# At most two weight blocks under way at once from block 116 on, in an eight-core decoder step

## The chip, the cores and the metric
One Trainium2 chip, all 8 NeuronCores, one launch. The metric is the device time in microseconds of the slowest core, as the median over the runs.

## What is computed
One inference step of a conditioned decoder of two layers (DEPTH = 2), width 1024, for a prompt of 512 tokens and for 8 samples of 4 tokens each. Layer 0 mixes with a convolution and a pooling branch, layer 1 with a chunked spatial gate; each is followed by a squared-ReLU MLP with a hidden width of 4096. The stretch that matters here is the MLP of layer 1, its gate and the final norm:

```python
        x = x + gt1 * out
        h = rmsnorm(x, g_ffn[l]) * (1 + sc2) + sh2
        f = jnp.square(jax.nn.relu(h @ w_ffn1[l])) @ w_ffn2[l]
        x = x + gt2 * f
    return rmsnorm(x, g_final), ...
```

The gate gt2 is itself a product, silu(c) @ w_ada, so its weights (1024 x 1024 for each gate, shift or scale) have to be read too. All weights are float32.

## The kernel before
Each core holds 128 token rows (four cores the prompt, four the samples), and every core reads all weights: `stream` is a list of 134 blocks of 1 MB ([128, 2048] float32), in the order in which they are used. Blocks are loaded into a ring of 11 slots (`raw`, RING = 11). SP issues all of them. Ahead of block n it waits until block n-11 has been used (`slot_free`, line 369): for a block of a projection that is the second half of its low part (`parts_ready`), for a block that only TensorE reads it is `block_used`. Every transfer is split over the core's 16 DMA engines, and each engine adds 1 to the slot's semaphore `raw_full` when its sixteenth has landed; `raw_landed(eng, n)` waits until all 16 have done so for block n.

A projection block is used in three steps. ScalarE rounds each half (128 x 1024) of it to `w_hi` (line 809), VectorE makes the remainder `w_lo` (line 1028), and TensorE multiplies the activations by both (line 606, 12 matmuls of 128x512 for a block). Blocks of the kind "ada" and "late" are read by TensorE straight from `raw` (lines 529 and 558).

The end of the stream is this. Blocks 99 to 130 are the 32 blocks of the MLP of layer 1: ffn1 and ffn2 in pieces of four blocks each, `ffn1` quarter 0 and 1, `ffn2` quarter 0, `ffn1` 2, `ffn2` 1, `ffn1` 3, `ffn2` 2 and 3. So block 116 is the second block of `ffn2` quarter 1, and block 130 the last of the MLP. Blocks 131, 132 and 133 ("late") are what is left of the weights of the gate gt2 of layer 1. Block 133 is loaded in two halves by two transfers, issued one right after the other (line 406); the second one has a semaphore of its own, `late_second`. TensorE works through `late_ada` (line 558) in the order of the blocks, spreads the first half of the gate over the rows (line 568), waits for the second half of block 133, and does the same for the second half. VectorE adds the bias to the gate (line 1167), multiplies (1173), adds to x (1138), and the final norm and two stores end the kernel (SP's is at line 408).

Nothing else is issued by SP between block 22 and the last store, so what waits at SP holds up only the blocks behind it and, at the very end, the store of the first half of y.

Of the kernel before, what the change touches and what calls it, by code (L numbers as in the profile page):

```python
# [68 lines left out]
ROWS = 2 * P  # L69
RING = 11  # L70
AHEAD = 3
HALVES = 4

DVE_TILES = AT - 2
# [168 lines left out]
def decoder_step(nc, I, O):  # L243
    ctx = ExitStack()
    with ctx:
        def sb(name, shape, dt=F32, where=ctx):
            return where.enter_context(nc.sbuf_tensor(name, shape, dt))
# [4 lines left out]
        raw = sb("raw", [P, RING, BLOCK])  # L252
        w_hi = sb("w_hi", [P, HALVES, D], F32R)
        w_lo = sb("w_lo", [P, HALVES, D], F32R)
        x = sb("x", [P, D])
# [96 lines left out]
        def raw_landed(eng, n):  # L352
            eng.wait_ge(raw_full[n % RING], 16 * (n // RING + 1))

        def parts_ready(eng, s, half):
            eng.wait_ge(lo_ready, 2 * s + half + 1)
# [9 lines left out]
        @block.sync  # L366
        def _(sp):
            def slot_free(n):

                before = n - RING  # L370
                if before < 0:
                    return
                if ORDER[before] in SPLIT_OF and ORDER[before][0] not in ("in_ab", "in_pool"):
                    parts_ready(sp, SPLIT_OF[ORDER[before]], 1)
                else:
                    sp.wait_ge(block_used, before + 1)

            def stream(lo, hi):
                for n in range(lo, hi):
                    slot_free(n)  # L380
                    sp.dma_start(raw[:, n % RING, :], I["stream"][n, :, 0:BLOCK]).then_inc(raw_full[n % RING], 16)  # L381

            sp.dma_start(early[:, :], I["early"]).then_inc(early_loaded, 16)
            stream(0, 1)
            sp.dma_start(x[:, :], I["x"]).then_inc(x_loaded, 16)
            stream(1, 2)
            sp.dma_start(x_halo[:, :], I["x_halo"]).then_inc(halo_loaded, 16)
            stream(2, RING)

            sp.dma_start(slot[:, :], I["slot"]).then_inc(slot_loaded, 16)  # L390
            sp.wait_ge(zeroed, 2)
            sp.dma_start(hist[0:LOADED, :], I["hist"]).then_inc(hist_loaded, 16)
            stream(RING, RING + 3)
            for g in range(GROUPS):
                sp.dma_start(gate_bias[32 * g:32 * g + COND, :, :], I["gate_bias"][g]).then_inc(bias_loaded, 16)
            sp.dma_start(w_pool[:, :, :], I["w_pool"]).then_inc(pool_w_loaded, 16)
            sp.dma_start(rows[:, :, :], I["rows"]).then_inc(rows_loaded, 16)
            stream(RING + 3, 2 * RING)
            sp.dma_start(ws_t[:, :, :], I["ws_t"]).then_inc(ws_loaded, 16)
            stream(2 * RING, len(ORDER) - 1)  # L400

            n = len(ORDER) - 1
            slot_free(n)
            for half, landed in enumerate((raw_full[n % RING], late_second)):
                cols = slice(half * D, (half + 1) * D)
                sp.dma_start(raw[:, n % RING, cols], I["stream"][n, :, cols]).then_inc(landed, 16)
            sp.wait_ge(out_ready[0], 1)
            sp.dma_start(O["y"][:, FIRST], xn[:, FIRST]).then_inc(y_stored, 16)
            sp.wait_ge(y_stored, 16 * 2)
            sp.wait_ge(state_stored, 16 * 3)  # L410
            sp.wait_ge(v_stored, 16)
# [75 lines left out]
        def _(pe):  # L487
# [107 lines left out]
            def product(name, out, k0, act, first, last, signal=True):  # L595
# [3 lines left out]
                for half in range(2):  # L599
                    parts_ready(pe, s, half)  # L600
                    n = (2 * s + half) % HALVES
                    w = (w_hi[:, n, :], w_lo[:, n, :])
# [194 lines left out]
        def _(act):  # L797
# [3 lines left out]
            def half_hi(name, half):  # L801
                n, s = BLOCK_OF[name], SPLIT_OF[name]
                if s >= 2 and half == 0:

                    act.wait_ge(half_used, s - 1)
                elif s >= 2:
                    act.wait_ge(block_used, SPLITS[s - 2] + 1)
                raw_landed(act, n)
                sc.activation(w_hi[:, (2 * s + half) % HALVES, :], raw[:, n % RING, half * D:(half + 1) * D], ACT.Copy)\  # L809
                  .then_inc(hi_ready, 1)  # L810

            def weights_hi(name):
                for half in range(2):
                    half_hi(name, half)
# [40 lines left out]
            def copy_out(dst, name, signal=None):  # L855
                full(act, name)
                sc.activation(dst, wide(at(name)), ACT.Copy).then_inc(freed(name), 1)

            def ffn_hi(layer, lo, hi):

                for name in ffn_order(layer)[lo:hi]:
                    weights_hi(name)
# [9 lines left out]
            def ffn(layer):  # L872
                order = ffn_order(layer)
                behind = transposed_behind(order)
                for n in range(len(order)):
                    if n in behind:
                        q = behind[n]
                        psum_pieces_hi(h_hi if q == QUARTERS - 1 else ft_hi, [("ft", layer, q, b) for b in range(2)])
                    name, _, q, c = order[n]
                    if name == "ffn1" and c == 3:  # L880
                        f = ("f", layer, q)
                        full(act, f)
                        if layer or q >= 2:

                            before = (layer, q - 2) if q >= 2 else (layer - 1, q + 2)
                            act.wait_ge(psum_full["T1"], FULL_OF[("ft", *before, 1)])
                        elif q == 0:

                            act.wait_ge(state_stored, 16 * 3)
                        sc.activation(r[:, q % 2, :], wide(at(f)), ACT.Relu).then_inc(relu_ready, 1)  # L890
                        act.wait_ge(relu_ready, layer * QUARTERS + q + 1)
                        act.sem_inc(freed(f), 1)
                        sc.activation(r[:, q % 2, :], r[:, q % 2, :], ACT.Square).then_inc(square_ready, 1)
                    if n + AHEAD < len(order):
                        weights_hi(order[n + AHEAD])

# [69 lines left out]
            copy_out(gates[:, 1, :], ("gate", 0, GT2))  # L966
            ffn_hi(0, 2, AHEAD)
            ffn(0)
# [21 lines left out]
            half_hi(("ffn1", 1, 0, 0), 1)  # L990
            ffn_hi(1, 1, AHEAD)
            ffn(1)
# [26 lines left out]
        def _(dve):  # L1019
# [3 lines left out]
            def half_lo(name, half):  # L1023

                n, s = BLOCK_OF[name], SPLIT_OF[name]
                dve.wait_ge(hi_ready, 2 * s + half + 1)
                buf = (2 * s + half) % HALVES
                dv.tensor_tensor(w_lo[:, buf, :], raw[:, n % RING, half * D:(half + 1) * D],  # L1028
                                 w_hi[:, buf, :].bitcast(F32), ALU.subtract).then_inc(lo_ready, 1)

            def weights_lo(name):
                for half in range(2):
                    half_lo(name, half)
# [95 lines left out]
            def psum_pieces_lo(lo, hi, names):  # L1129
                for b, name in enumerate(names):  # L1130
                    k = slice(4 * b, 4 * b + 4)
                    piece(lo[:, k, :].rearrange("p k t -> p (k t)"), at(name)[:, 0, :],
                          hi[:, k, :].rearrange("p k t -> p (k t)"), name)
                    dve.wait_ge(piece_lo, PIECE_OF[name] + 1)
                    dve.sem_inc(freed(name), 1)
# [54 lines left out]
            def ffn(layer):  # L1190
                order = ffn_order(layer)
                behind = transposed_behind(order)
                for n in range(len(order)):
                    if n in behind:
                        q = behind[n]
                        lo, hi = (h_lo, h_hi) if q == QUARTERS - 1 else (ft_lo, ft_hi)
                        psum_pieces_lo(lo, hi, [("ft", layer, q, b) for b in range(2)])
                    if n + AHEAD < len(order):
                        weights_lo(order[n + AHEAD])
                    if layer == 0 and n == 0:  # L1200
# [336 lines left out]
```

## Time and profile before
| | us |
|---|---|
| median of 2 runs | 450.74 |
| lowest, highest | 449.78, 451.71 |
| the profiled execution, its own time | 451.8 |
| span of its slowest core (core 2) | 450.3 |
| spans of the other seven cores | 447.5 to 449.3 |

The profile is of core 2. Its own time, 451.8 us, is 1.5 us more than the span from the first to the last instruction, and 1.1 us more than the median of the two runs. Times inside the trace count from the start of the span.

### The profile page before, as it was taken

To read this page: it belongs to the slowest core of one execution; us is meant where nothing else is said; L and a number is where in the kernel's file an instruction comes from. 1 tells how busy PE (TensorE), PEld (TensorE's weight loads), DVE (VectorE), ACT (ScalarE), POOL (GpSimd) and SP (SyncE) were. 2 spreads that over 40 slices of the span, in tenths; PEclk is the share of its full clock that TensorE was granted. 3 is DMA by queue.
4 is the path that set the end of the run, shared out by engine and by line. 5 is a ranking of instruction groups with operands and counts; after the bars stand their busy time and mean duration, and the time that the engine had idled before them with its cause. 6 is when DMAs were issued, how large, how long until landed. Compare 5 with 4: busy or idle time off the path is not lost.

```text
span 450.3 us, 7195 instructions; the slowest of 8 cores (447.5 to 450.3 us)
## 1 busy us (share of the span) xinstructions
PE 369.4 (82%) x2321; PEld 269.4 (60%) x2321; DVE 297.0 (66%) x413; ACT 242.6 (54%) x300; POOL 34.4 (8%) x90
## 2 busy tenths in 40 slices
PE   1474999987775999989899986957938999999892
PEld 0132679854434677868676454845627878788671
DVE  0426668774526888788695545756758789787854
ACT  1104472763405778777773335516425987877742
POOL 8630007400000000000000000000000000000000
PEclk9985899999956999999999768969966999999996
DMA  7999999999999999999999999999999999999961
GB/s 191 323 335 319 341 333 336 339 311 330 336 338 329 336 334 342 330 336 340 333 340 330 333 329 341 338 341 334 328 342 333 338 334 344 330 336 341 328 209 48
DMA packets 20845, 144.18 MB, mean 320 GB/s; under 512 B 2381, under 2 KB 2637, under 8 KB 3785
## 3 DMA queue, kind: packets, MB, share of 16 engines
q1 hardware_dynamic: 20442, 142.82, 95.1%
q0 software_dynamic: 224, 0.66, 0.4%
q8 instruction: 19, 0.31, 0.3%
q10 hardware_dynamic: 144, 0.26, 0.2%
q14 instruction: 16, 0.13, 0.1%
HBM read 142.54 MB, written 1.18 MB: 319 GB/s over the span
## 4 chain that ended last, share of the span: by engine, by line
DMA 52%; PE 29%; DVE 10%; issue 4%; ACT 3%; SPq 2%; DVEq 0%; ACTq 0%
DMA raw<-in_stream 52%; PE psum L606 17%; DVE w_lo L1028 5%; PE psum L697 3%; PE psum L529 3%; ACT w_hi L809 2%; PE psum L504 1%; PE psum L621 1%; SPq L381 1%; PE psum L779 1%; PE psum L516 1%; DVE h L1115 1%; DVE h L1110 1%; DVE h_lo L1122 0%; PE psum L558 0%
## 5 line engine op out<-in xcount | busy, mean ns | idle before, releaser
L1028 DVE TENSOR_TENSOR w_lo<-raw,w_hi 128x1024 fp32r<-128x1024 f32 x172 | 203.1, 1222 | 64.2 <-ACT w_hi L809 60.0
L809 ACT ACTIVATE w_hi<-raw 128x1024 fp32r<-128x1024 f32 x172 | 174.6, 1053 | 102.2 <-DMA raw<-in_stream 78.5
L606 PE MATMUL psum<-w_hi,h_hi 128*128 128x512 f32 x248 | 103.7, 418 | 32.6 <-DVE w_lo L1028 32.4
L606 PE MATMUL psum<-w_lo,h_hi 128*128 128x512 f32 x248 | 100.5, 405 | 0.0
L606 PE MATMUL psum<-w_hi,h_lo 128*128 128x512 f32 x248 | 100.3, 404 | 0.0
L606 PEld LDWEIGHTS psum<-w_hi,h_hi 128*128 128x128 f32 x248 | 49.0, 198 | 52.3 <-issue 42.5
L529 PE MATMUL psum<-raw,cT 128*32 128x256 f32 x720 | 55.1, 449 | 28.0 <-DMA raw<-in_stream 28.0
L529 PEld LDWEIGHTS psum<-raw,cT 128*32 128x32 f32 x720 | 24.0, 123 | 55.7 <-issue 47.5
L606 PEld LDWEIGHTS psum<-w_hi,h_lo 128*128 128x128 f32 x248 | 48.8, 197 | 11.1
L606 PEld LDWEIGHTS psum<-w_lo,h_hi 128*128 128x128 f32 x248 | 49.2, 198 | 9.5
L606 PE MATMUL psum<-w_hi,ft_hi 128*128 128x512 f32 x96 | 38.9, 405 | 6.0 <-DVE w_lo L1028 5.7
L606 PE MATMUL psum<-w_lo,ft_hi 128*128 128x512 f32 x96 | 38.0, 396 | 0.0
L606 PE MATMUL psum<-w_hi,ft_lo 128*128 128x512 f32 x96 | 38.0, 396 | 0.0
L606 PEld LDWEIGHTS psum<-w_hi,ft_hi 128*128 128x128 f32 x96 | 18.1, 188 | 13.8 <-issue 9.9
L471 POOL TENSOR_SCALAR gates<-ident,early 128x128 f32<-128x128 f32 x31 | 19.3, 636 | 25.8 <-PE psum L697 25.6
L843 ACT ACTIVATE h_hi<-h 128x512 fp32r<-128x512 f32 x10 | 6.3, 627 | 27.5 <-DVEq L1118 26.7
L606 PEld LDWEIGHTS psum<-w_hi,ft_lo 128*128 128x128 f32 x96 | 18.1, 188 | 4.4
L606 PEld LDWEIGHTS psum<-w_lo,ft_hi 128*128 128x128 f32 x96 | 18.1, 188 | 3.9
L1275 DVE SCALAR_TENSOR_TENSOR acc<-a_ext,early,acc 128x128 f32<-128x128 f32 x60 | 18.1, 374 | 0.5 <-DVE slot L1284 0.3
L484 POOL DMA_DIRECT2D out_v<-v x1 | 0.5, 518 | 214.5 <-DVE v L1346 214.5
L1077 DVE STREAM_TRANSPOSE mod_t<-psum 128x256 f32<-128x256 f32 x8 | 3.6, 447 | 13.9 <-PE psum L529 13.9
L697 PE MATMUL psum<-a_ext,diag 128*128 128x128 f32 x62 | 12.1, 276 | 0.3 <-ACT diag L870 0.3
(137 smaller groups left out, 273.4 us busy)
## 6 DMA issues: line engine op xcount, KB each, us to landing
raw<-in_stream SPq DMA_DIRECT2D x133, 1024.0 KB, 29.7
raw<-in_stream SPq DMA_DIRECT2D x2, 512.0 KB, 29.5
x<-in_x SPq DMA_DIRECT2D x1, 512.0 KB, 9.1
ws_t<-in_ws_t SPq DMA_DIRECT2D x1, 512.0 KB, 26.4
w_pool<-in_w_pool SPq DMA_DIRECT2D x1, 256.0 KB, 24.3
out_y<-xn SPq DMA_DIRECT2D x1, 256.0 KB, 2.5
out_y<-xn ACTq DMA_DIRECT2D x1, 256.0 KB, 2.9
slot<-in_slot SPq DMA_DIRECT2D x1, 197.0 KB, 33.8
```

The source lines that it names most:

```text
L381: sp.dma_start(raw[:, n % RING, :], I["stream"][n, :, 0:BLOCK]).then_inc(raw_full[n % RING], 16)
L471: g.tensor_scalar(pool_diag[:, tap % POOL_DIAGS, :], ident, vec[:, w:w + 1], None, ALU.mult)\
L504: mm = nc.tensor.transpose(out[0:ap.shape[1], 0, i * rows_in:(i + 1) * rows_in], ap, ident[0:rows_in, 0:rows_in])
L516: mm = nc.tensor.matmul(out[:, b, :], ones[:, :], rows[:, i, b * BANK:(b + 1) * BANK], start=True, stop=True)
L529: mm = nc.tensor.matmul(out[32 * grp:32 * grp + 32, 0, 0:GW], cT[:, k, :], raw[:, n % RING, src:src + GW], start=(k == 0), stop=(k == KT - ...
L606: mm = nc.tensor.matmul(out[:, b, :], act[a][:, k0 + kk, :], w[c][:, piece * BANK:(piece + 1) * BANK], start=(first and kk == 0 and i == 0 ...
L621: mm = nc.tensor.matmul(out[32 * grp:32 * grp + 32, 0:parts * P], h_halo[:, k0 + kk, :], w[:, kk, grp], start=(first and kk == 0), stop=(l ...
L697: mm = nc.tensor.matmul(conv[:, bank, 0:P], matrix[:, tap % n, :], a_ext[:, tile, first:first + P], start=(tap == 0), stop=(tap == TAPS - ...
L809: sc.activation(w_hi[:, (2 * s + half) % HALVES, :], raw[:, n % RING, half * D:(half + 1) * D], ACT.Copy)\
L843: sc.activation(dst, src, ACT.Copy).then_inc(piece_hi, 1)
L1028: dv.tensor_tensor(w_lo[:, buf, :], raw[:, n % RING, half * D:(half + 1) * D], w_hi[:, buf, :].bitcast(F32), ALU.subtract).then_inc(lo_rea ...
L1275: dv.scalar_tensor_tensor(acc[:, j, :], src, w, acc[:, j, :], ALU.mult, ALU.add)\
```

## The change
Ahead of each block from 116 on, SP first waits until the block issued two before it has landed whole, and then, as before, until its slot in the ring is free. So when block n is issued, block n-1 is the only other one that can still be under way. For block 133 the wait stands once, ahead of its two halves. Nothing else changes: the blocks, their order, their slots, and the program of every other engine stay as they are.

```diff
@@ -69,6 +69,8 @@
 ROWS = 2 * P
 RING = 11
 AHEAD = 3
+
+THIN_FROM, UNDER_WAY = 116, 2
 HALVES = 4
 
@@ -370,6 +372,9 @@
                 before = n - RING
                 if before < 0:
                     return
+                if n >= THIN_FROM:
+
+                    raw_landed(sp, n - UNDER_WAY)
                 if ORDER[before] in SPLIT_OF and ORDER[before][0] not in ("in_ab", "in_pool"):
                     parts_ready(sp, SPLIT_OF[ORDER[before]], 1)
                 else:
```

These are the last transfers in SP's program before the change, with what each waits for:

```order
L381 DMA raw<-in_stream 128x2048 [waits lo_ready] x23
L406 DMA raw<-in_stream 128x1024 [waits lo_ready]
L406 DMA raw<-in_stream 128x1024
L408 DMA out_y<-xn 128x512 [waits out_ready0]
```

And these after it, from block 131 on (blocks 116 to 130 read the same, each with the semaphore of its own slot; lines 386, 411 and 413 are lines 381, 406 and 408 of before):

```order
L386 DMA raw<-in_stream 128x2048 [waits raw_full8,lo_ready]
L386 DMA raw<-in_stream 128x2048 [waits raw_full9,lo_ready]
L411 DMA raw<-in_stream 128x1024 [waits raw_full10,lo_ready]
L411 DMA raw<-in_stream 128x1024
L413 DMA out_y<-xn 128x512 [waits out_ready0]
```

No instruction has moved; seventeen single-block transfers and the first half of block 133 have one wait more.

## Rows read from the trace of the kernel before

**Rows 1.** The page: span, busy time, and the chain that ended last, by engine
```profile
span 450.3 us, 7195 instructions; the slowest of 8 cores (447.5 to 450.3 us)
PE 369.4 (82%) x2321; PEld 269.4 (60%) x2321; DVE 297.0 (66%) x413; ACT 242.6 (54%) x300; POOL 34.4 (8%) x90
DMA 52%; PE 29%; DVE 10%; issue 4%; ACT 3%; SPq 2%; DVEq 0%; ACTq 0%
```

**Rows 2.** Busy time by stretch: PE, PEld, DVE, ACT, POOL, granted clock, DMA share, GB/s
```profile
382.00:391.00 9.00, 9.00 (x45) 7.48 (x43) 8.23 (x8) 7.66 (x9) 0.00 (x0) 1.00 1.00 332
391.00:400.00 9.00, 8.85 (x39) 6.84 (x38) 7.17 (x7) 7.57 (x8) 0.00 (x0) 1.00 0.99 332
400.00:410.00 10.00, 10.00 (x50) 8.33 (x49) 8.25 (x8) 7.71 (x9) 0.00 (x0) 1.00 1.01 338
410.00:420.00 10.00, 9.15 (x44) 7.13 (x43) 6.89 (x7) 7.07 (x8) 0.00 (x0) 1.00 1.00 333
420.00:430.00 10.00, 9.06 (x40) 7.10 (x39) 8.48 (x9) 7.19 (x10) 0.00 (x0) 1.00 1.00 326
430.00:437.70 7.70, 7.49 (x36) 5.48 (x38) 4.72 (x4) 3.58 (x5) 0.00 (x0) 1.00 0.60 214
```

**Rows 3.** Waits, 391 to 434 us: engine, line, what it waited for, times, longest
```profile
ACT w_hi L809 <- DMA raw<-in_stream: 9.1, 9, 1.5
PE psum L606 <- DVE w_lo L1028: 1.8, 2, 0.9
```

**Rows 4.** The same view, 339 to 391 us
```profile
ACT w_hi L809 <- PE psum L606: 10.4, 24, 2.3
```

**Rows 5.** Issue of block 114, then 116 (last start, us), and time to landing
```profile
L381 SPq DMA_DIRECT2D raw<-in_stream x1: 327/327/327, 352.6 to 352.6; - x1
DMA to landing us min/median/max: 27.1/27.1/27.1
...
L381 SPq DMA_DIRECT2D raw<-in_stream x1: 328/328/328, 359.5 to 359.5; - x1
DMA to landing us min/median/max: 26.5/26.5/26.5
```

**Rows 6.** Chain that ended last, end: start, us, what (block 130 first)
```profile
399.67 32.42 DMA raw<-in_stream
432.18 1.07 ACT w_hi L809
433.34 1.24 DVE w_lo L1028
434.57 0.14 issue
434.71 3.01 PE psum L606 x12
437.72 1.93 PE psum L558 x64
439.74 0.30 DVE gate_rows L1167
```

**Rows 7.** DMA share in tenths and GB/s, 430 to 450 us, slices of 0.5 us
```profile
DMA  9798986754321020000000000000000000039930
GB/s 295 287 385 303 328 270 246 295 221 172 156 115 82 41 90 25 25 25 25 0 0 0 0 0 0 0 0 0 0 0 0 0 0 0 0 147 385 381 135 0
```

**Rows 8.** Issue and landing of the two halves of block 133
```profile
L406 SPq DMA_DIRECT2D raw<-in_stream x2: 2396/2878/3360, 408.5 to 411.0; - x2
DMA to landing us min/median/max: 28.9/29.5/30.1
```

**Rows 9.** DMA issues, page: KB each, median us from issue to landing
```profile
raw<-in_stream SPq DMA_DIRECT2D x133, 1024.0 KB, 29.7
out_y<-xn SPq DMA_DIRECT2D x1, 256.0 KB, 2.5
out_y<-xn ACTq DMA_DIRECT2D x1, 256.0 KB, 2.9
early<-in_early SPq DMA_DIRECT2D x1, 130.5 KB, 3.2
```

**Rows 10.** Timeline of the end: start us, us, engine, line, idle before
```profile
440.61 0.65 PE L558 MATMUL psum<-raw,cT 128*32 128x128 f32 x16
441.67 0.29 DVE L1167 TENSOR_TENSOR gate_rows<-psum,gate_rows 128x128 f32<-128x128 f32 x1 [0.17 <-DVE xn L1173]
```

## Prediction
> **What bounds the kernel now.** Start with the page. No compute engine is full: TensorE is busy 82% of the span, VectorE 66%, ScalarE 54%, and over half of the chain that ended last (52%) is transfers of the stream [rows 1]. So read next the busy time by stretch, in the part that the change can touch. From 382 us to 430 us the DMA share stands at 0.99 to 1.01 and moves 326 to 338 GB/s [rows 2]: a block of 1.049 MB takes 1.049 / 0.334 = 3.14 us. TensorE is almost full too: from 391 to 437.7 us it lacks 0.15 + 0 + 0.85 + 0.94 + 0.21 = 2.15 us, all at a granted clock of 1.00 [rows 2]. The waits of that stretch say who is late: ScalarE waits for blocks nine times, 9.1 us in total, at most 1.5 us; TensorE waits 1.8 us for the low parts [rows 3]. Before it, from 339 to 391 us, the same ScalarE line waits for TensorE instead, 10.4 us [rows 4]. So the end of the kernel is set by the landing of the blocks, with a second bound (TensorE) only 2.15 us behind it. That number matters: however much better the transfers become from block 116 on, the projections cannot end more than about 2.15 us earlier.
>
> The two issues show how deep the queue is. Block 114 is issued at 352.6 us and lands 27.1 us later, at 379.7; block 116 is issued at 359.5 us and lands at 386.0 [rows 5]. 26.5 / 3.14 is 8.4 blocks under way. The chain then shows what follows the last block of the MLP, number 130: issued at 399.67, landed after 32.42 us at 432.1, then ScalarE, VectorE, 3.01 us of matmuls, and the products with the late blocks until 439.7 [rows 6].
>
> The last view is the DMA share at the end. If the 16 DMA engines were in step, the share would fall from 1 to 0 at once. It falls slowly instead, from 0.9 at 431 us through 0.5 at 434.5 to a last trickle at 439.5 [rows 7]; the last half block, issued at 411.0, lands 28.9 us later, at 439.9 [rows 8]. The bytes after 430 us are the sum of the GB/s figures up to 439.5 (3386) times 0.5 us, 1.69 MB; at 334 GB/s they would have been through at 435.1 us. So a mean engine is about 4.8 us ahead of the slowest, and a block counts as landed only by the slowest. The rate of a single engine can be read here too: 334 / 16 = 20.9 GB/s in the full stretch [rows 2], and 25 GB/s when only a trickle is left [rows 7]. An engine's part of a block (65.5 KB) so takes 3.14 us in company and 2.62 us nearly alone.
>
> **What the change does, step by step.** It adds one wait to 18 issues. Behind the waiting instruction stand only the later blocks and the last store, so nobody but the stream is held. The waits themselves cost SP nothing that counts.
>
> *The start.* Block 116, issued at 359.5 us now, is issued when 114 has landed, 379.7 us: 20 us later [rows 5]. What hides this is the queue: at 379.7 the slowest engine still has all of block 115 to do (3.14 us, until 382.9). The mean engine, 4.8 us ahead, would have finished 115 at about 378 and stands still until the first bytes of 116 come. This idle time is not lost on the landing, since the slowest engine never stands still. Cost 0. If the others' pause lets the slowest run at 2.62 in place of 3.14 us a block, it gains 0.5 us for each of one or two blocks; I take -0.3.
>
> *The steady state.* With two under way, block n lands a fixed time F plus its transfer T after block n-2, unless the transfers are back to back anyhow. Two blocks in F + T, so there is no gap as long as F + T is under 2 x 3.14 = 6.28 us. F loaded is not in the trace. The nearest rows are small transfers: stores of 256 KB land in 2.5 and 2.9 us, a load of 130.5 KB in 3.2 us [rows 9]. Less their own transfer at 25 GB/s an engine (0.66 and 0.33 us) F is 1.8 to 2.9 us. With T from 2.62 to 3.14 that makes 4.4 to 6.0 us, under 6.28: no gap on average, with 0.3 to 1.9 us in hand.
>
> That rest is all the slack that an engine now has against the slowest. Before, one engine's hiccup was absorbed by a queue of 8 blocks. Its price lies between nothing and, if every block paid its own scatter, the drift of 4.8 us over 134 blocks taken as a random walk, 4.8 / 11.6 = 0.41 us a block, times the 15 blocks 116 to 130: 6.2 us. I choose near the lower end, 0.05 us a block or 0.8 us, because the slack in hand exceeds 0.41 us over most of its range. Block 130 so lands 0.8 - 0.3 = 0.5 us later, and the projections end 0.5 us later, at 438.2.
>
> *The tail.* Here the change takes something away. Now the last 7.8 us (432.1 to 439.9) bring three blocks to the slowest engine [rows 6, 8], 2.6 us each, since its companions have finished. In step, three blocks take 9.4 us: 1.6 us more. The second half of block 133 then lands at 439.9 + 0.5 + 1.6 = 442.0. Now its products start at 440.61, 0.7 us after it has landed [rows 10], so they start 1.4 us later than now, and everything behind them (gate rows at 441.67, now [rows 10], products, norm, store) shifts by as much.
>
> *The sum.* The 0.5 us at block 130 is inside these 1.4 us. 451.8 + 1.4 = 453.2 us against the profile's own time. That execution is 1.1 us over the median of the runs, so in terms of the median it is 450.74 + 1.4 = 452.1; core 2, the slowest, has the longest scatter to lose, the others end 1 us and more before it, and I take off 0.1: 452.0 us, +0.3%.
>
> **Rivals.**
> *A, the slow engine is helped.* If what stretches a part of a block from 2.62 to 3.14 us is the load of the other engines, an engine that waits gives its share to the one that is behind, and all 16 end together. The balanced end was 435.1 in place of 439.9; less a scatter of 1 us and the pause at the start, the blocks land 1 to 3 us earlier, and TensorE's 2.15 us cap the gain. For it: the 25 GB/s of the lone engine. Against it: it is seen only where the neighbour cores are ending as well. Time 448.6 to 450.9, about 449.8. The Trainium skill (HBM Reference, section Specifications (TRN2)) says that two cores share the bandwidth of one memory stack and that one alone gets more; the 25 against 20.9 GB/s agrees with it, and both cores of a pair do the same thing at the same time here, so it supports this rival only in part.
> *B, two are too few (slower).* If F under load is larger than the small transfers on a nearly idle queue show, each block costs (F + T) / 2. It decides at F + T = 6.28; at 7.28 each of 18 blocks takes 0.5 us more, 9 us in all, which is 2%: 460 us. A milder form, F + T = 6.8, costs 0.26 x 18 = 4.7 us, plus 1 us of tail: 456.4. For it: F is measured in the first and last microseconds only. Against it: F would have to be over 3.1 to 3.7 us to cost anything, and 4.1 to 4.7 us for the 2%, where the largest of three rows gives 2.9. The Trainium skill (HBM Reference, section Latency) gives 0.2 us for an access and 2 us at high load; by that alone 1.8 us would be added to F, an estimate of 3.6 to 4.7 us from that page, and this rival would hold. No row here shows a small transfer under load.
> *C, the wait does nothing*, because block n-2 has landed by the time that the slot is free. The rows exclude it: block 116 would be issued 20 us before block 114 lands [rows 5].
>
> **How the numbers follow.** The forecast (+0.3 to +3 us against the median) has 0.55; A has 0.25; B in its mild form (up to +9 us) 0.14, in its strong form 0.04; 0.02 is left for a gain beyond TensorE's cap, which no row supports. A measurement of this kernel tells about 2% from no change; 2% is 9 us. So faster 0.02, same 0.94, slower 0.04. The range goes from 449.2, most of A, to 456.2, the mild form of B; the forecast's own range is 451.0 to 453.7.
>
> **What would show it.** Right: in the changed profile, the median time to landing of blocks 116 to 133 falls from some 30 us to 5 to 6.5 us; the DMA share from 385 to 430 us stays at 0.9 or more with 320 GB/s or more; at the end it falls within 1 to 2 us instead of 9; block 130 lands within 1 us of 432.1. For A: GB/s as before at a lower DMA share, ScalarE's waits for blocks under 9.1 us, TensorE without gaps after 391 us. For B: GB/s under 310 after 385 us, and ScalarE waiting over 14 us. Wrong altogether would be a change ahead of block 114, where the two kernels are the same.

## The result: 1.6% slower

The changed kernel takes 458.24 us in the median of 11 runs, the kernel before 451.58 us in 10 runs of the same group. The ratio is 1.0159 with an interval of 1.0125 to 1.0193. Some executions of any kernel fall into a slower state and take some per cent longer, two of the ten of the kernel before among them, and every ratio here leaves these out. The medians differ by 6.7 us, and by the ratio the change costs 7.2 us, where 1.3 us had been forecast; 458.24 us is outside the range (449.2 to 456.2). By the 2% bound it counts as no change; by its interval it is clearly slower.

### The profile after

The profiled execution took 457.9 us, again with core 2 as the slowest. First the page, whose lines answer to [rows 1] and [rows 9]: span, chain by engine, issues with KB and median us to landing.

```profile
span 455.8 us, 7213 instructions; the slowest of 8 cores (452.2 to 455.8 us)
DMA 62%; PE 22%; DVE 7%; issue 3%; ACT 2%; SPq 2%; DVEq 0%; ACTq 0%
raw<-in_stream SPq DMA_DIRECT2D x133, 1024.0 KB, 28.5
raw<-in_stream SPq DMA_DIRECT2D x2, 512.0 KB, 7.3
```

The stream's share of the chain is up from 52% to 62%. Next the busy time by stretch, which answers to [rows 2] (PE, PEld, DVE, ACT, POOL, granted clock, DMA share, GB/s).

```profile
391.00:400.00 9.00, 8.85 (x39) 6.85 (x38) 7.08 (x6) 5.98 (x7) 0.00 (x0) 1.00 0.95 297
400.00:410.00 10.00, 9.04 (x43) 6.98 (x42) 6.77 (x6) 6.65 (x8) 0.00 (x0) 1.00 0.97 289
410.00:420.00 10.00, 8.79 (x43) 6.92 (x41) 7.35 (x8) 7.98 (x8) 0.00 (x0) 1.00 0.97 313
420.00:430.00 10.00, 8.91 (x39) 6.61 (x36) 8.65 (x10) 7.00 (x8) 0.00 (x0) 1.00 0.93 309
```

The last two columns matter most. The rate is 289 to 313 GB/s where it was 326 to 338. The DMA share hardly tells: 0.93 to 0.97 in place of 0.99 to 1.01. Over one and the same stretch, 386 to 420 us, the two kernels compare like this (before, then after):

```profile
386.00:420.00 34.00, 33.00 (x150) 26.36 (x150) 26.94 (x24) 26.59 (x28) 0.00 (x0) 1.00 0.99 333
```

```profile
386.00:420.00 34.00, 31.67 (x143) 24.79 (x141) 25.22 (x23) 24.99 (x26) 0.00 (x0) 1.00 0.97 297
```

A block of 1.049 MB takes 3.15 us before and 3.53 us after. Divided by share and 16 engines, a busy engine moves 21.0 GB/s before and 19.1 GB/s after. So most of what is lost is not a gap in which the engines stand idle; while they count as busy, they are slower.

The waits say who pays. First what SP waits for from 359 to 440 us, then the waits of the engines from 391 to 440 us (total us, times, longest), which answer to [rows 3]:

```profile
SPq L355 <- DMA raw<-in_stream: 75.2, 18, 24.2
```

```profile
ACT w_hi L814 <- DMA raw<-in_stream: 13.3, 12, 2.2
PE psum L611 <- DVE w_lo L1033: 3.8, 7, 1.2
```

All 18 new waits hold, the first for 24.2 us. ScalarE waits for blocks 13.3 us where it waited 9.1 (the prediction's sign for its rival B was over 14), and 320 GB/s or more, its own sign of being right, was not reached. The issues themselves, from 385 to 435 us (blocks 118 to 132), show the round trip from issue to landing:

```profile
L386 SPq DMA_DIRECT2D raw<-in_stream x15: 327/328/328, 385.5 to 434.1; - x15
DMA to landing us min/median/max: 6.2/6.8/8.0
```

Block 130 is issued at 427.6 us and lands at 434.0, where it landed at 432.1 before [rows 6]:

```profile
L386 SPq DMA_DIRECT2D raw<-in_stream x1: 327/327/327, 427.6 to 427.6; - x1
DMA to landing us min/median/max: 6.4/6.4/6.4
```

And the chain that ended last has a form that was not there before, with one link for every second block (start, us, what):

```profile
354.48 27.11 DMA raw<-in_stream
381.72 6.98 DMA raw<-in_stream
388.82 7.01 DMA raw<-in_stream
395.94 6.58 DMA raw<-in_stream
...
417.86 6.46 DMA raw<-in_stream
424.44 6.25 DMA raw<-in_stream
430.81 6.83 DMA raw<-in_stream
437.76 0.33 SPq L411
438.09 0.05 issue
438.14 7.78 DMA raw<-in_stream
445.92 0.14 issue
446.06 1.09 PE psum L563 x16
```

Landing, next issue, landing: from 354 us until block 133 lands, the chain is the stream and the issues between alone. The eight links from 381.7 to 437.7 us bring 16 blocks, 3.5 us a block. The second half of block 133 lands at 438.14 + 7.78 = 445.9 us in place of 439.9 [rows 8], 6.0 us later. From there to the end the two kernels take nearly the same, 9.9 us (of a span of 455.8) and 10.4 (of 450.3). The end of the stream, in slices of 0.5 us from 430 to 450 us, answers to [rows 7]:

```profile
DMA  9999978989999999998459898931000000000000
GB/s 360 344 360 410 328 213 213 311 360 377 360 360 213 279 344 295 377 410 205 90 156 270 262 361 369 393 148 74 33 25 25 0 0 0 0 0 0 0 0 0
```

The share stays high until 443 us, and the last bytes come by 445.5, where the fall took 9 us before: the engines are in step, as was intended. But from 439.5 to 440.5 us there is a hole (90 and 156 GB/s), between the landing of block 131, the issue of block 133, and the first of its data.

### The profile page after: what moved, and what is told of

Same layout as the page of the kernel before. It is cut to its first block, busy times and chain, and to the rows that moved or that the text cites. A ratio compares the mean times of both kernels' runs of the same rounds, so it can differ in the third digit from the quotient of the medians.

```text
span 455.8 us, 7213 instructions; the slowest of 8 cores (452.2 to 455.8 us)
## 1 busy us (share of the span) xinstructions
PE 369.6 (81%) x2321; PEld 270.3 (59%) x2321; DVE 297.1 (65%) x413; ACT 242.6 (53%) x300; POOL 34.5 (8%) x90
## 4 chain that ended last, share of the span: by engine, by line
DMA 62%; PE 22%; DVE 7%; issue 3%; ACT 2%; SPq 2%; DVEq 0%; ACTq 0%
DMA raw<-in_stream 62%; PE psum L611 11%; DVE w_lo L1033 3%; PE psum L702 3%; PE psum L534 3%; SPq L386 2%; ACT w_hi L814 1%; PE psum L626 1%; PE psum L548 1%; PE psum L784 1%; DVE h_lo L1127 1%; PE psum L521 0%; DVE h L1243 0%; DVE h L1120 0%; DVE h L1115 0%
## 5 line engine op out<-in xcount | busy, mean ns | idle before, releaser
L611 PE MATMUL psum<-w_hi,h_hi 128*128 128x512 f32 x248 | 105.1, 424 | 37.4 <-DVE w_lo L1033 37.4
L611 PE MATMUL psum<-w_lo,h_hi 128*128 128x512 f32 x248 | 101.9, 411 | 0.0
L534 PE MATMUL psum<-raw,cT 128*32 128x256 f32 x720 | 52.0, 431 | 27.7 <-DMA raw<-in_stream 27.7
L476 POOL TENSOR_SCALAR gates<-ident,early 128x128 f32<-128x128 f32 x31 | 19.2, 635 | 24.3 <-PE psum L702 24.2
L702 PE MATMUL psum<-a_ext,gates 128*128 128x128 f32 x62 | 12.3, 279 | 0.0
```

Source lines behind the costliest of these rows:

```text
L476: g.tensor_scalar(pool_diag[:, tap % POOL_DIAGS, :], ident, vec[:, w:w + 1], None, ALU.mult)\
L534: mm = nc.tensor.matmul(out[32 * grp:32 * grp + 32, 0, 0:GW], cT[:, k, :], raw[:, n % RING, src:src + GW], start=(k == 0), stop=(k == KT - ...
L611: mm = nc.tensor.matmul(out[:, b, :], act[a][:, k0 + kk, :], w[c][:, piece * BANK:(piece + 1) * BANK], start=(first and kk == 0 and i == 0 ...
L702: mm = nc.tensor.matmul(conv[:, bank, 0:P], matrix[:, tap % n, :], a_ext[:, tile, first:first + P], start=(tap == 0), stop=(tap == TAPS - ...
```

## The experiments

Three theories stood against each other. T1: a round trip with too little in hand; when a block is issued, the engines have one block left, and that is not enough. T2: the engines held in step pay for the slowest of 16 at every block, whatever the limit. T3: being in step is a gain that something else hides. A fourth, T4, came later: 2 MB under way are too little, however they are refilled. The groups ran on different chips (the kernel before took 445.4 to 451.9 us), so each kernel is compared with the kernel before of its own group. The rates in GB/s come from traces of different chips and are the weaker measure: with two under way, the slowest cores of three groups moved 297, 290 and 302 GB/s from 386 to 420 us.

### Three under way

```diff
-THIN_FROM, UNDER_WAY = 116, 2
+THIN_FROM, UNDER_WAY = 116, 3
```

> At most three under way from block 116 on, otherwise as the changed kernel. Theory T1 (the wait costs a gap, because a block lands 6.8 us in the median after its issue when two are under way, and two blocks in 6.9 us is 3.45 us a block against 3.14): with three, three blocks in about 7 us would be 2.3 us, faster than the 3.14 us that the memory gives, so no gap: time to landing 9 to 9.8 us, GB/s after 385 us back at 325 or more, block 130 lands by 432, median of the run within 2 us of the kernel before, about 452. Theory T2 (engines held in step pay the slowest of 16 at each block, whatever the latency): most of the loss stays, since three blocks hold them almost as closely as two: about 455 to 457. Theory T3 (engines in step share better, a gain that the gap hides in the changed kernel): faster than before by 1 to 2 us, 449.5 to 450.5.

Measured: 444.77 us against 445.39, ratio 0.9985 (0.9969 to 1.0002). Busy time by stretch, then time to landing after 379 us:

```profile
386.00:420.00 34.00, 33.74 (x154) 27.04 (x153) 28.51 (x27) 28.34 (x31) 0.00 (x0) 1.00 0.99 340
```

```profile
DMA to landing us min/median/max: 7.0/9.2/9.8
```

One more block removes the whole loss; the median of 9.2 us is three blocks of 3.07 us. At the end of the stream, in slices of 0.5 us from 430 us on, the share falls as steeply as with two, so the engines are in step here too:

```profile
DMA  9741000000000000000001995000000000000000
```

T2 falls: being in step costs the stream nothing. T3 gets next to nothing, 0.6 us, but this run can't show all that it might be worth. Its chain from 390 us to the end of the products is TensorE, not the stream, and ScalarE waits for blocks only 2.3 us:

```profile
389.75 11.33 PE psum L611 x48
401.95 11.09 PE psum L611 x48
...
419.64 11.16 PE psum L611 x48
430.80 1.93 PE psum L563 x64
```

### One under way

```diff
-THIN_FROM, UNDER_WAY = 116, 2
+THIN_FROM, UNDER_WAY = 116, 1
```

> Only one block under way from block 116 on. This measures the issue to landing time with nothing of the core's own stream beside it. T1: the fixed part F is 3.5 to 4.2 us and the transfer 2.6, so each block takes 6.1 to 6.8 us; 18 blocks cost 18 x (6.1 to 6.8 less 3.14) = 53 to 66 us, less the 3 to 5 us by which the tail and TensorE were late anyway: 500 to 517 us. If F were the 1.8 to 2.9 us of the small transfers (my prediction), a block would take 4.4 to 5.5 us and the kernel 475 to 494 us. T2 says nothing else on this run.

Measured: 485.79 us, one run, against 445.39. T1's numbers missed; the small transfers of [rows 9] were right. The time to landing after 379 us, then the slices of 0.5 us from 440 to 460 us:

```profile
DMA to landing us min/median/max: 3.8/5.1/6.0
```

```profile
DMA  9970003949998200094998920009789982005759
GB/s 393 410 328 33 0 0 49 180 164 377 426 442 360 98 0 0 0 147 131 442 426 377 492 82 0 0 0 197 197 344 426 459 377 98 0 0 82 115 164 442
```

A block alone lands 5.1 us after its issue. Less the 2.6 us of transfer that the prediction read from the lone engine, the fixed part is 2.5 us, inside the predicted 1.8 to 2.9. The second row shows of what a block consists when nothing covers it: about 1.5 us without data, then about 1 us in which the share is already 0.3 to 0.9 and the rate at most 200 GB/s, then mostly 344 to 492 GB/s. The slow beginning of a block counts as busy time of the engines. If two blocks overlapped perfectly, this round trip would allow 5.2 / 2 = 2.6 us a block, less than the memory's 3.14. The changed kernel takes 3.5. So the round trip of a block alone, measured while each core moves only some 210 GB/s, does not tell whether two are enough at the full rate.

### Only the last three blocks

```diff
-THIN_FROM, UNDER_WAY = 116, 2
+THIN_FROM, UNDER_WAY = 131, 2
```

> At most two under way only for the last three blocks (131, 132, 133); the blocks 116 to 130 are issued as in the kernel before. T1: block 130 lands as before (432 at the latest), the projections lose nothing; block 131 is issued only when 129 has landed, 428.9, so the engines in front run dry, and three blocks take a first wait and then 3.5 us each and about 5 us for the last: the second half of block 133 lands at about 442 to 444 in place of 439.9, time 2 to 4 us over before, 453.5 to 455.5. If the tail has no share in the loss: within 1 us of before.

Measured: 446.95 against 445.39 us, ratio 1.0048 (1.0030 to 1.0066): 2.1 us by the ratio, the lower end of T1. The chain of this run shows the same links at the very end, and nothing of the kind before:

```profile
392.41 29.11 DMA raw<-in_stream
421.65 6.72 DMA raw<-in_stream
428.50 0.33 SPq L411
428.88 6.25 DMA raw<-in_stream
```

### Only the MLP's blocks

```diff
-                if n >= THIN_FROM:
+                if THIN_FROM <= n < 131:
```

> At most two under way for blocks 116 to 130, and no such wait for the last three blocks, which are issued as soon as their slots are free. T1: block 130 lands 2 us late as in the changed kernel (434), the last three follow back to back at 3 us each and end at 442.5 to 443.5; time 2.5 to 4 us over before, 454 to 455.5, so about 3 us of the 6.7 us of the changed kernel go away. If the loss is all in the per-block gap and none in the tail, it stays at 457 to 458.

Measured: 450.95 against 445.39 us, ratio 1.0134 (1.0112 to 1.0156), 6.0 us. T1's 2.5 to 4 us missed; the loss stayed near the other expectation (457 to 458, which is 5.4 to 6.4 us over). Freeing the last three blocks brings back about 1.4 us (1.0165, below, less 1.0134), and even that is not resolved, as the two intervals overlap. ScalarE's wait for blocks after 379 us is 14.0 us in 13 waits here. Most of the loss is there already when only the blocks 116 to 130 are held back.

### The changed kernel again

No edit; it stands beside the next three on one chip.

> The changed kernel itself, so that the other kernels of this group stand beside it on one chip. Every theory: ratio to the kernel before 1.0125 to 1.0193, as first measured; about 6 to 8 us over before.

Measured: 453.84 against 446.76 us, ratio 1.0165 (1.0118 to 1.0211). The loss is the same on another chip.

### From block 60 on, and from block 124 on

```diff
-THIN_FROM, UNDER_WAY = 116, 2
+THIN_FROM, UNDER_WAY = 60, 2
```

> At most two under way from block 60 on, 56 blocks earlier than in the changed kernel. T1: the loss is a price per block, 0.31 to 0.38 us (3.45 to 3.52 us a block against 3.14): 56 more blocks cost 17 to 21 us, less what the stretches hide in which compute is late; with the 6 to 8 us of the changed kernel 20 to 29 us over before. If the loss were one of the start and of the end only (engines standing still once, tail), it would stay at 6 to 9 us.

Measured: 470.99 against 446.76 us, two runs, ratio 1.0542 (1.0502 to 1.0581), 24.2 us.

```diff
-THIN_FROM, UNDER_WAY = 116, 2
+THIN_FROM, UNDER_WAY = 124, 2
```

> At most two under way from block 124 on, so 10 blocks in place of 18. T1: the price per block of 0.31 to 0.38 us falls on the 7 blocks 124 to 130 (2.2 to 2.7 us), the tail of the last three costs its 1.6 to 2 us as before: 3.8 to 4.7 us over before, ratio 1.008 to 1.011. If the loss comes mostly from the moment at which the engines are brought into step, it is as large as in the changed kernel, 6 to 7 us.

Measured: 455.30 against 451.64 us, ratio 1.0078 (1.0049 to 1.0107), 3.5 us.

The loss is a price per block, and a loss at the start or at the end only is excluded. From 18 blocks to 74 it grows by (24.2 - 7.4) / 56 = 0.30 us a block. With 3, 10, 18 and 74 blocks it is 2.1, 3.5, 7.4 and 24.2 us; the steps between the small groups (0.2, then 0.5 us a block) come from different chips whose intervals reach 1 to 2 us to either side, and say little on whether the price is even. With 10 blocks the loss is just under T1's 3.8 us.

### Refill by half blocks

Both kernels issue each block from 116 on as two halves of its columns. In the first each half waits for the same half two blocks before, in the second both wait for the whole block two before.

```diff
+                    for half in range(2):
+                        if n - UNDER_WAY < THIN_FROM or half == 1:
+                            raw_landed(sp, n - UNDER_WAY)
+                        else:
+                            first_landed(sp, n - UNDER_WAY)
+                        cols = slice(half * D, (half + 1) * D)
```

> From block 116 on each block is two transfers of 512 KB, and each half is issued when the same half two blocks before has landed: the limit of 2 MB under way is that of the changed kernel, but it is refilled by half blocks, so that 1.5 MB and not 1 MB stand queued at each issue. T1 (at the issue of a block the engines have one block, 3.1 us or less of work, in hand, and the next block's data flow only after about as long): 1.5 MB is 4.7 us, the gap goes away; ratio to before 0.998 to 1.006, block 130 within 1 us of before. T4 (what costs is the amount under way, 2 MB, whatever the refill): as the changed kernel, ratio 1.012 to 1.019. If smaller descriptors (4 KB) cost something themselves, the companion run with whole-block waits shows it.

```diff
+                    for half in range(2):
+                        if half == 0:
+                            raw_landed(sp, n - UNDER_WAY)
+                        cols = slice(half * D, (half + 1) * D)
```

> The same halves as two transfers, but both issued together once the whole block two before has landed. Control for the run with fine refill: T1 and T4 both say as the changed kernel, ratio 1.012 to 1.019; above that by what 4 KB descriptors and a second issue (0.33 us) cost; if it comes out as fast as the fine refill, then the split and not the refill was the cure.

Measured: 452.74 us, ratio 1.0124 (1.0106 to 1.0141) with fine refill, and 456.52 us, ratio 1.0212 (1.0191 to 1.0232) with whole-block waits, both against 446.76. Taken alone, 1.0124 lies within T4's expectation. But the two kernels have the same halves, the same 2 MB and the same chip, and differ only in the moment of the refill, which is worth 0.9%. The price of the split alone came from a third kernel, the same halves without any limit:

```diff
-                        if n - UNDER_WAY < THIN_FROM or half == 1:
-                            raw_landed(sp, n - UNDER_WAY)
-                        else:
-                            first_landed(sp, n - UNDER_WAY)
```

> The halves of columns (4 KB packets) from block 116 on without any limit: issued as soon as the slot is free, as in the kernel before. This is the price of the split alone. If the packets of 4 KB explain what was left of the loss with fine refill: 310 to 320 GB/s and ratio 1.006 to 1.012. If not (T4): 330 GB/s and ratio 0.998 to 1.004.

Measured: 454.20 against 451.92 us, ratio 1.0054 (1.0033 to 1.0075), just under the first expectation's 1.006, at 321 GB/s:

```profile
386.00:420.00 34.00, 31.95 (x140) 25.08 (x139) 26.51 (x25) 26.02 (x28) 0.00 (x0) 1.00 0.99 321
```

So about 0.5% is the split, with its smaller packets and its second issue together. That also fits the whole-block waits, 1.0212 against 1.0165 for the changed kernel. What the limit costs with fine refill is then, as an estimate across two chips, 1.0124 / 1.0054 = 1.007, in place of 1.016: with the same 2 MB under way, more than half of the loss goes away. T4 in its strict form falls, and T1 is right in part only, since it asked for all of it.

A split by partitions was meant to keep the packets at 8 KB:

```diff
-                        cols = slice(half * D, (half + 1) * D)
-                        sp.dma_start(raw[:, n % RING, cols], I["stream"][n, :, cols])\
+                        part = slice(half * (P // 2), (half + 1) * (P // 2))
+                        sp.dma_start(raw[part, n % RING, :], I["stream"][n, part, 0:BLOCK])\
```

> As the run with half blocks and fine refill, but each block from 116 to 132 is split by partitions (rows 0 to 63, then 64 to 127), so that its packets stay at 8 KB; block 133 keeps its two halves of columns, each issued when the matching half of 131 has landed. At most four halves, 2 MB, under way; at each issue three halves are still queued. T1 (the work in hand at the issue is too little): 1.5 MB in hand, 4.7 us, is more than the 3 us until the next data flow: 320 GB/s or more from 386 to 420 us, ratio 1.000 to 1.007. T4 (2 MB under way are too little however they are refilled): about 300 to 310 GB/s and ratio 1.011 to 1.017. The run with halves of columns gave 1.0124 at 310 GB/s, between the two, with its packets at 159 ns for 4 KB in place of 309 ns for 8 KB.

Measured: 479.91 against 451.92 us, ratio 1.0614 (1.0595 to 1.0634), outside both theories. It answers another question:

```profile
386.00:420.00 34.00, 25.54 (x110) 19.33 (x108) 18.03 (x17) 17.16 (x18) 0.00 (x0) 1.00 1.02 220
```

The engines are busy all the time and move 220 GB/s: a transfer into 64 of the 128 partitions runs an engine at 13.8 GB/s in place of 21. The Trainium skill (DMA: Bandwidth & Descriptors, section The descriptor swizzle) states that partitions 0 to 63 are written through the even ports and 64 to 127 through the odd ones, so such a half reaches 8 of 16; this run, with its lower rate at a full share, agrees with that but does not show the ports. For the question of the refill it is void.

### Only the moment of the issue

These two keep the limit's form and move the issue. The first issues block n when ScalarE has rounded the second half of block n-3, in the median 1.0 us before block n-2 lands (block 127 goes out at 415.05 us, block 125 lands at 416.15); the lead is uneven, from 0.15 to 1.75 us, and block 118 alone goes out 1 us after the landing. The second waits for the same step of block n-2, some 2.2 us after it has landed (for block 133, for the landing itself).

```diff
-                    raw_landed(sp, n - UNDER_WAY)
+                    sp.wait_ge(hi_ready, 2 * SPLIT_OF[ORDER[n - UNDER_WAY - 1]] + 2)
```

> From block 116 on SP issues a block when ScalarE has rounded the second half of the block three before it (in place of: when the block two before has landed). Where ScalarE waits for the blocks, that is 2.1 us after block n-3 lands, so about 1.0 to 1.4 us before block n-2 lands: the issue comes that much earlier, at most three are under way, and only for that moment. T1 (one block in hand at the issue is too little, by some tenths of a us): 1.0 us more in hand closes nearly the whole gap, 325 GB/s or more from 386 to 420 us, block time under 3.2 us, ratio 0.998 to 1.005. If it needs a whole third block under way all the time, most of the loss stays: 1.010 or more.

```diff
-                    raw_landed(sp, n - UNDER_WAY)
+                    if ORDER[n - UNDER_WAY] in SPLIT_OF:
+                        sp.wait_ge(hi_ready, 2 * SPLIT_OF[ORDER[n - UNDER_WAY]] + 2)
+                    else:
+                        raw_landed(sp, n - UNDER_WAY)
```

> From block 116 on SP issues a block when ScalarE has rounded the second half of the block two before it, about 2.1 us after that block has landed, 2.1 us later than in the changed kernel. T1: two blocks in each round trip, and the round trip grows by up to the delay: from 6.9 to 8.0 to 9.0 us for two blocks, so 4.0 to 4.5 us a block in place of 3.45, 15 to 18 blocks x 0.55 to 1.05 = 8 to 19 us on top of the changed kernel's 7: 15 to 26 us over before. If only the number under way counted: 6 to 9 us over before.

Measured: early 454.70 against 451.72 us, ratio 1.0077 (1.0057 to 1.0097); late 467.08 us, one run that can be compared, 15.5 us over the 451.6 of the kernel before and so at the lower end of T1's 15 to 26. The stretch 386 to 420 us, early and then late:

```profile
386.00:420.00 34.00, 31.47 (x141) 24.45 (x140) 25.24 (x23) 24.90 (x27) 0.00 (x0) 1.00 0.99 311
```

```profile
386.00:420.00 34.00, 27.43 (x116) 20.16 (x115) 22.49 (x20) 18.89 (x21) 0.00 (x0) 1.00 0.77 259
```

One microsecond earlier halves the loss and does not end it; the run fell between its two expectations. Put in order of the moment of the issue, the time over the kernel before is 3.4% at 2.1 us late, 1.6% in the changed kernel, 0.8% at about 1 us early, and nothing with three under way, that is one whole block early. The rates go the same way: 259, 297, 311, and 330 to 340 GB/s. So a shift of one or two microseconds costs or gives back a part of the loss, and no step from all to nothing is seen.

The two runs also test the simplest form of rival B, in which two blocks always take one round trip of fixed length, 6.9 us. Two microseconds later, a block would then take (6.9 + 2.1) / 2 = 4.5 us; at 259 GB/s it takes 4.05. One microsecond earlier it would take 3.0, less than the 3.15 of the kernel before, and nothing would be lost; 0.8% is. So a fixed round trip does not explain the loss either.

### A version that beats both?

```diff
-THIN_FROM, UNDER_WAY = 116, 2
+THIN_FROM, UNDER_WAY = 30, 3
```

> At most three under way, from block 30 on instead of from 116. Theory T3 (engines held in step bring each block's last part earlier): in the first run with three, from 116 on, the last engine was only 1.4 us behind the median one, against 5 us, and the ratio was 0.9985; from block 30 on the same holds for a hundred blocks, so all stalls that end with a landing end 1 to 3 us earlier, TensorE's late stretches too: ratio 0.993 to 0.998. Theory T1 alone (three are enough, and no more than that): 0.998 to 1.002. If three are on the edge, a small price per block shows: 0.03 us x 100 blocks = 3 us, 1.007.

Measured: 450.92 against 451.64 us, ratio 0.9977 (0.9955 to 0.9998).

```diff
-THIN_FROM, UNDER_WAY = 116, 2
+THIN_FROM, UNDER_WAY = 30, 4
```

> At most four under way from block 30 on. With three from 30 on the ratio was 0.9977 (0.9955 to 0.9998). If three still cost a little per block and the engines' closeness is what gains, four should show 0.995 to 0.998; if the gain comes from the closeness alone and four let the engines drift again, 0.998 to 1.001.

Measured: 451.80 against 451.72 us, ratio 1.0003 (0.9992 to 1.0013). Three under way may be worth 0.2%, four nothing. The 0.9977 is at the upper edge of what T3 expected (0.993 to 0.998). Three is the smallest limit that costs nothing, and over a hundred blocks it gains about 1 us, by the interval 2 us at most. Here TensorE does not hide it as above: ScalarE waits for blocks 8.8 us from 391 to 434 us, nearly as long as before [rows 3]:

```profile
ACT w_hi L814 <- DMA raw<-in_stream: 8.8, 9, 1.5
```

## Why the prediction was wrong

**What bounds the kernel: right.** The stream sets the end, with TensorE close behind. The change slowed the stream and the kernel followed.

**The start: right.** Block 116 was issued at 379.2 us (379.7 forecast) and landed at 385.4 us, against 386.0 before [rows 5]: 0.6 us earlier where 0.3 was forecast. The engines' standing still costs this landing nothing.

**The steady state: this step failed.** The prediction compared F + T with two block times, found no gap, and priced the rest at 0.05 us a block, 0.8 us. Measured are 0.30 us a block by the run from block 60 on, and 6.0 us where only the blocks 116 to 130 are held back. That was inside the bound that the prediction itself had worked out, 0.41 us a block or 6.2 us, near whose lower end it chose. The sum F + T was right for a block alone, 5.1 us; whether F stays at 2.5 us at the full rate, no run shows. What the runs do show is that the comparison has no threshold where the prediction put one: the simple sum leaves 1.1 us in hand and the rate is already down from 333 to 297 GB/s, and a shift of the issue by 1 or 2 us moves the loss in both directions.

The landings say where it went. On core 2 block 116 lands 0.6 us earlier, the 14 blocks from there to block 130 take 2.5 us more, and the last three 4.1 us more, 6.0 us in all; the forecast was -0.3, +0.8 and +1.6. Core 2 hides a part: its 14 blocks were the slowest of all cores before as well (3.29 us each). In the medians of all eight cores the three terms are -1.5, +4.5 and +3.0 us, and 4.5 us over 14 blocks is again 0.3 us a block.

**The tail: right in kind, too small.** Forecast were 1.6 us more for the last three blocks. They take 445.9 - 434.0 = 11.9 us in place of 7.8, so 4.1 more, since the hole before block 133's data comes on top. In time the tail alone is worth less: 2.1 us when it alone is thinned, about 1.4 us when it alone is freed.

**Rival A (the slow engine is helped): no.** The engines did get into step, but with two under way the stream slowed. With three, where it did not slow, the ratio is 0.9985 from block 116 on, in a trace in which TensorE sets the end, and 0.9977 from block 30 on. That is 0.6 and 1 us, where the rival had 2.15 us as its cap and about 1 us as its centre; so it may hold in small for three under way, and does not for two.

**Rival B (two are too few), mild form, 0.14: the direction was right, the reason is not shown.** It named F + T = 6.8 us and 456.4 us, 5.7 us over its 450.74. Measured were 6.8 us to landing and 7.2 us of loss. That the landings agree is no proof: with two always under way, the time to landing is two block times whatever limits the rate. A block alone has F = 2.5 us, not the 3.1 to 3.7 that the rival asked for, but that was at 211 GB/s a core. A fixed round trip of 6.9 us gives neither the early nor the late run. The reading of the Trainium skill's HBM Reference (section Latency), by which 1.8 us would come on top of F, is not borne out with one block under way at 211 GB/s a core; at the full rate no run shows F by itself.

**Rival C (the wait does nothing): no**, 75.2 us of waiting.

**What stays open.** Why a busy engine moves 19.1 GB/s with two blocks under way and 21.0 with many. The run with one shows that each block begins with about a microsecond at no more than 200 GB/s, and it is plausible that a deep queue lays these beginnings over each other. The single packets of the traces point the same way. In the run with one block, the first packet of an engine takes 0.4 to 1.1 us and nearly all later ones 0.31 us. Of the 8 KB packets from 386 to 420 us, 9% take over 0.8 us in the changed kernel and 4% before. That these slow packets are the first of their blocks was not shown for the changed kernel, and no run isolates it. Nor was the slowest engine's part tried: an issue on the landing of only some of the 16 parts would show it.

## What to carry to other kernels

Do not decide how many transfers must be under way by comparing one transfer's round trip with the number under way times the transfer time: here that sum, measured on a block alone, left 1.1 us in hand, and the stream still lost 11% of its rate. Add a whole transfer on top; in this stream three of 1 MB were free, and two cost 0.3 us a block. And read GB/s, not the DMA share: the share went from 0.99 to 0.97 while the rate fell by a tenth. If the price of a step is bounded between nothing and 6 us by nothing better than an argument, the range should reach the upper end.

## What the hardware showed unexpectedly

- A block issued to idle queues has no data for about 1.5 us, then about 1 us at no more than 200 GB/s with the engines counted busy, then mostly 344 to 492 GB/s (the run with one under way).
- Transfers into 64 partitions move 220 GB/s at full DMA share, against 333 into 128.
- Issuing each block as two halves of its columns (rows of 4 KB in place of 8), with the queue as deep as before, costs 0.5% of the kernel over 18 blocks (1.0054), with 321 GB/s from 386 to 420 us.
- Before the change the 16 engines end some 9 us apart [rows 7], and bringing them together gained 0.15% from block 116 on and 0.23% from block 30 on, three under way.
